# Own rows' output, up and down products of the second layer as three rounded products each

**Profiler page.** The page is one execution under the profiler, slowest core; times in us unless marked ns, Lnnn a source line. Parts: engine busy times, 40 slices in busy tenths (PEclk is TensorE's granted clock), DMA queues, the critical chain, the costliest instruction groups (busy, mean ns, idle before and its releaser), DMA issues.

```text
span 2338.2 us, 45854 instructions; the slowest of 8 cores (2323.7 to 2338.2 us)
## 1 busy us (share of the span) xinstructions
PE 2142.9 (92%) x19695; PEld 1861.7 (80%) x19695; DVE 1182.1 (51%) x2249; ACT 704.7 (30%) x1297; POOL 73.5 (3%) x133
## 2 busy tenths in 40 slices
PE   6899899898888987799999999999999999999887
PEld 4556666666566876598999999999999898778887
DVE  4236655566644977435644554455445853442412
ACT  5434443454434223313211111111121422342100
POOL 1000000000000200000000000000000000111000
PEclk8899999999878989899999999999999999999998
DMA  9210301204222220030111111111111023325685
GB/s 297 77 37 21 108 13 53 86 20 129 95 94 81 65 91 20 19 118 28 54 55 37 37 55 55 37 37 55 55 37 45 28 73 103 97 91 172 200 241 155
DMA packets 150381, 185.11 MB, mean 79 GB/s; under 512 B 4494, under 2 KB 139061, under 8 KB 149924
## 3 DMA queue, kind: packets, MB, share of 16 engines
q1 hardware_dynamic: 142712, 162.06, 22.0%
q0 software_dynamic: 6576, 19.48, 2.8%
q10 hardware_dynamic: 892, 0.65, 0.1%
HBM read 176.02 MB, written 6.14 MB: 78 GB/s over the span
## 4 chain that ended last, share of the span: by engine, by line
PE 72%; DVE 13%; issue 8%; ACT 5%; ACTq 1%; DMA 0%; POOL 0%; DVEq 0%; POOLq 0%
PE banks L976 69%; DVE x_buffer L1937 3%; PE banks L980 3%; DVE work L1931 2%; DVE mix_buffer L1931 2%; DVE w_lo L1931 2%; ACT work L2873 1%; DVE work L1937 1%; ACT L2873 1%; ACT x_buffer L2873 1%; DVE h_buffer L1937 1%; DVE h_buffer L1931 1%; ACTq L2886 1%; ACT mix_buffer L2876 0%; DVE work L1940 0%
## 5 line engine op out<-in xcount | busy, mean ns | idle before, releaser
L1937 DVE SCALAR_TENSOR_TENSOR x_buffer<-banks,modT,x_buffer 128x684 f32<-128x684 f32 (+2 forms) x408 | 234.4, 575 | 136.2 <-PE banks L976 124.7
L1931 DVE TENSOR_TENSOR work<-work 128x64 f32<-128x64 f32 (+7 forms) x210 | 113.1, 539 | 311.4 <-ACT work L2873 305.7
L976 PE MATMUL banks<-h_hi,w_hi 128*128 128x342 f32 (+1 forms) x1152 | 246.5, 322 | 8.5 <-DVE h_lo L1937 5.6
L976 PE MATMUL banks<-h_hi,w_lo 128*128 128x342 f32 (+1 forms) x1152 | 245.7, 321 | 0.0
L976 PE MATMUL banks<-h_lo,w_hi 128*128 128x342 f32 (+1 forms) x1152 | 245.7, 321 | 0.0
L976 PE MATMUL banks<-h_buffer,weight_ring 128*128 128x342 f32 (+1 forms) x672 | 229.3, 475 | 13.8 <-ACT h_buffer L2873 9.8
L976 PEld LDWEIGHTS banks<-h_hi,w_hi 128*128 128x128 f32 x1152 | 194.2, 189 | 12.3 <-issue 8.5
L2873 ACT ACTIVATE work<-banks 128x256 f32<-128x256 f32 (+5 forms) x134 | 65.8, 491 | 442.0 <-PE banks L976 438.8
L976 PEld LDWEIGHTS banks<-h_hi,w_lo 128*128 128x128 f32 x1152 | 194.9, 189 | 0.0
L976 PEld LDWEIGHTS banks<-h_lo,w_hi 128*128 128x128 f32 x1152 | 194.6, 189 | 0.0
L976 PEld LDWEIGHTS banks<-h_buffer,weight_ring 128*128 128x128 f32 x672 | 121.8, 194 | 77.3 <-issue 27.4
(11 more groups left out here) (315 smaller groups left out, 3134.8 us busy)
## 6 DMA issues: line engine op xcount, KB each, us to landing
weight_ring<-in_w_ada SPq DMA_DIRECT2D x48, 1024.0 KB, 5.5
weight_ring<-in_w_up SPq DMA_DIRECT2D x32, 1024.0 KB, 5.4
weight_ring<-in_w_down SPq DMA_DIRECT2D x32, 1024.0 KB, 5.1
weight_ring<-in_diff_w_qkv SPq DMA_DIRECT2D x12, 1024.0 KB, 5.7
weight_ring<-in_w_out SPq DMA_DIRECT2D x8, 1024.0 KB, 6.7
weight_ring<-in_w_in_ab SPq DMA_DIRECT2D x12, 512.0 KB, 5.9
x_spill<-x_buffer SPq DMA_DIRECT2D x1, 4112.0 KB, 24.7
x_buffer<-x_spill SPq DMA_DIRECT2D x1, 4112.0 KB, 13.8
```

The source lines that it names most:

```text
L976: return nc.tensor.matmul(out, lhsT, rhs, start=start, stop=stop)
L1931: do(v.tensor_tensor(out, x, y, op), *steps)
L1937: do(v.scalar_tensor_tensor(out=out, in0=x, scalar=s, in1=y, op0=o1, op1=o2), *steps)
```

**Old kernel.**

- median of 3 runs: 2360.28 us (2354.19 to 2361.72)
- the profiled execution's own time: 2340.18 us
- its span (slowest core, core 7): 2338.2 us
- PE matmul busy: 2142.9 us, 92%
- PE weight load busy: 1861.7 us, 80%
- VectorE busy: 1182.1 us, 51%
- ScalarE busy: 704.7 us, 30%
- stage of the own rows' products (first to last of them): 2165.5 to 2317.9 us

**Computes.**

```python
# layer 1, after the attention; o is (rows, 8 heads, 128)
o = (o * lax.rsqrt(jnp.mean(o * o, axis=-1, keepdims=True) + RMS_EPS)
     * W['diff_subln'].astype(F32) * (1.0 - LAMBDA_INIT))
x = x + g_m * (y @ W['w_out'][layer])                       # 1024 x 1024
h = rmsnorm(x, W['norm_mlp'][layer]) * (1.0 + sc_f) + sh_f
x = x + g_f * (jnp.square(jax.nn.relu(h @ W['w_up'][layer])) @ W['w_down'][layer])   # 1024 x 4096 x 1024
return rmsnorm(x, W['norm_f']), ..., v_rows                 # v_rows: the core's own value rows go out too
```

**Patch.** Each block of the own rows' output, up and down weights is now cast to w_hi by ScalarE and w_lo = w - w_hi is made by VectorE, into one of four pairs of buffers (in the places of the work, h and x buffers); the activations are split in the same way, and each f32 matmul becomes three fp32r ones. A ring slot is free once w_lo is made. The own value rows of the first three V blocks are picked out in the V tiles 10, 28 and 30, and those of the fourth where all four were picked before. The own rows' q product stays f32.

```diff
+OWN_VALUES = {10: 0, 28: 1, 30: 2}
...
+        self.ow = [[rounded(f"own_w_{n}{i}", buf, first + k * 2048, 2048)
+                    for k, n in enumerate(("hi", "lo"))]
+                   for i, (buf, first) in enumerate((("work", 12336), ("h_buffer", 0), ("h_buffer", 4096), ("x_buffer", 2048)))]
...
-        self.vown = self.hbuf[:, 7 * D:8 * D]
+        self.vown = self.xbuf[:, 0:D]
...
+                elif before is not None and before >= AT_OUT[1]:
+                    sp.wait_ge(*when("own_lo", before))
...
+        def own_split(n0, src, ready):
+
+            for n in range(n0, n0 + 4):
+                i = n_own[0]
+                n_own[0] += 1
+                hi, lo = (w.rearrange("p (k c) -> p k c", k=KT) for w in m.own_pair(n))
+                if i >= 4:
+                    pe.wait_ge(*when("own_free", i - 4))
+                pe.wait_ge(*when("own_lo", n))
+                for half in range(2):
+                    out, fs = banks[:, i % 4, half * TO:half * TO + TO], slice(half * P, half * P + P)
+                    for k in range(KT):
+                        if n == n0 and not half and k % 2 == 0:
+                            pe.wait_ge(*when(*ready, k // 2))
+                        mm(out, hi[:, k, fs], src[0][:, k, :], k == 0, False)
+                        mm(out, hi[:, k, fs], src[1][:, k, :], False, False)
+                        last = mm(out, lo[:, k, fs], src[0][:, k, :], False, k == KT - 1)
+                last.then_inc(*sig("pe", ("own_done", i)))
...
-        own_items(AT_OUT[1], 4, m.oo, ("o_normed",), True)
+        own_split(AT_OUT[1], m.own_in, ("oo_lo",))
         own_sums("mlp")
         for q in range(4):
-            own_items(AT_MLP[1] + 8 * q, 4, m.ho, ("own_h", "mlp", 3) if q else ("own_h", "mlp"), q == 0)
-            own_items(AT_MLP[1] + 8 * q + 4, 4, m.mo, ("own_hidden", q), True)
+            own_split(AT_MLP[1] + 8 * q, m.own_in, ("ho_lo",))
+            own_split(AT_MLP[1] + 8 * q + 4, m.own_hid, ("mo_lo", q))
...
+            if u in OWN_VALUES:
+                i = OWN_VALUES[u]
+                ve.wait_ge(*when("o_done", 2 * i + 1))
+                own_rows(m.vown[:, 256 * i:256 * i + 256], lambda c: m.V[:, i, c, :], CORES, ("v_rows", i))
...
+        def own_low(i):
+
+            n = AT_OUT[1] + i
+            if n < N_ITEMS:
+                hi, lo = m.own_pair(n)
+                ve.wait_ge(*when("own_hi", n))
+                tt(lo, m.slot(n), hi, ALU.subtract, ("own_lo", n))
...
-                hid = m.mo[:, 2 * k:2 * k + 2, :]
-                tt(hid, hid, hid, ALU.mult, ("own_hidden", q, k))
+                ks = slice(2 * k, 2 * k + 2)
+                tt(m.sqo[:, ks, :], m.mo[:, ks, :], m.mo[:, ks, :], ALU.mult)
+                ve.wait_ge(*when("mo_hi", q, k))
+                tt(m.own_hid[1][:, ks, :], m.sqo[:, ks, :], m.own_hid[0][:, ks, :], ALU.subtract, ("mo_lo", q, k))
+                own_low(i - 4 + 3)
...
+        def own_high(i):
+
+            n = AT_OUT[1] + i
+            if n < N_ITEMS:
+                ac.wait_ge(*when("weights_in", n))
+                if i >= 4:
+                    ac.wait_ge(*when("own_done", i))
+                elif i == 3:
+                    ac.wait_ge(*when("o_done", 5))
+                    ac.wait_ge(*when("v_rows", 2))
+                else:
+                    ac.wait_ge(*when("v_done", N_VT - 1))
+                cp(m.own_pair(n)[0], m.slot(n), ("own_hi", n))
```

More of the change, by code:

```diff
@@ L233 @@
               "o_sq_own o_summed_own o_std_own",
-    "own": "x_own h_own k_own v_own q_own own_done own_free own_squares own_summed own_std own_x own_h own_hidden own_relu",
+    "own": "v_rows own_hi own_lo oo_hi oo_lo ho_hi ho_lo mo_hi mo_lo x_own h_own k_own v_own q_own own_done own_free own_squares own_summed own_std own_x own_h own_hidden own_relu",
 }.items() for step in steps.split()}
@@ L521, in __init__ @@
                               for i, n in enumerate(("hidden_hi", "hidden_lo")))
+        self.ow = [[rounded(f"own_w_{n}{i}", buf, first + k * 2048, 2048)
+                    for k, n in enumerate(("hi", "lo"))]
+                   for i, (buf, first) in enumerate((("work", 12336), ("h_buffer", 0), ("h_buffer", 4096), ("x_buffer", 2048)))]
+        acts = [rounded(f"own_{n}", "mix_buffer", i * KT * TO, KT * TO).rearrange("p (k t) -> p k t", k=KT)
+                for i, n in enumerate(("in_hi", "in_lo", "hidden_hi", "hidden_lo"))]
+        self.own_in, self.own_hid = acts[0:2], acts[2:4]
         self.whi, self.wlo = ([rounded(f"w_{n}{s}", buf, first + i * 2048, 2048)
@@ L733, in pair, with own_pair @@
         return (n - AT_OUT[0]) % 2
+    def own_pair(self, n):
+        return self.ow[(n - AT_OUT[1]) % 4]
     def slot(self, n):
@@ L1334, in _, with own_items @@
         n_own = [0]
-        def own_items(n0, items, src, ready, by_pair=False):
+        def own_items(n0, items, src, ready):
             for n in range(n0, n0 + items):
@@ L1341, in own_items @@
                 pe.wait_ge(*when("weights_in", n))
-                if n == n0 and not by_pair:
+                if n == n0:
                     pe.wait_ge(*when(*ready))
@@ L1347, in own_items @@
                     for k in range(KT):
-                        if by_pair and n == n0 and not half and k % 2 == 0:
-                            pe.wait_ge(*when(*ready, k // 2))
                         last = mm(banks[:, i % 4, half * TO:half * TO + TO], m.wblock(n)[:, k, half * P:half * P + P],
@@ L2313, in beside_values, with values_own, own_input_low @@
                 cp(dst[:, :, OWN:TO], rep(src[:, :, 1], NS))
+        def values_own(i, *steps):
+            own_rows(m.vown[:, 256 * i:256 * i + 256], lambda c: m.V[:, i, c, :], CORES, *steps)
+        def own_low(i):
[4 more added lines that the diff above has]
+                tt(lo, m.slot(n), hi, ALU.subtract, ("own_lo", n))
+        def own_input_low(name, c):
+            ks = slice(4 * c, 4 * c + 4)
+            ve.wait_ge(*when(name + "_hi", c))
+            tt(m.own_in[1][:, ks, :], (m.oo if name == "oo" else m.ho)[:, ks, :], m.own_in[0][:, ks, :], ALU.subtract,
+               (name + "_lo", 2 * c), (name + "_lo", 2 * c + 1))
         ve.wait_ge(*when("v_done", N_VT - 1))
         beside_values()
+        own_low(0)
         ve.wait_ge(*when("os_ready", 0))
@@ L2321, in _ @@
         cp(m.oo[:, :, OWN:TO], banks[:, 7, 0:256].rearrange("p (h s) -> p h s", s=32)[:, :, 0:4], ("os_done", 0), ("oT_done",))
+        own_low(1)
         def scaled_outputs(heads, cols, *steps):
@@ L2330, in _ @@
             ve.wait_ge(*when("o_std_own", c))
-            scaled_outputs(slice(4 * c, 4 * c + 4), slice(0, OWN), ("o_normed", 2 * c), ("o_normed", 2 * c + 1))
+            scaled_outputs(slice(4 * c, 4 * c + 4), slice(0, OWN), ("o_normed", c))
+            if c:
+                own_input_low("oo", 0)
+        own_input_low("oo", 1)
+        own_low(2)
         n_own = [4]
@@ L2358, in own_norm @@
                 tt(m.ho[:, ks, :], m.ho[:, ks, :], m.sf[:, ks, :], ALU.add, ("own_h", step, k))
+                if k == 2:
+                    own_input_low("ho", 0)
+            if step == "mlp":
+                own_input_low("ho", 1)
         own_residual(m.g_m, "mlp")
         own_norm("mlp")
-        own_rows(m.vown.rearrange("p (q d) -> p q d", q=4), lambda c: m.V[:, :, c, :], CORES, ("v_own",))
+        values_own(3, ("v_own",))
         for q in range(4):
@@ L3319, in _, with own_input_high @@
         cp(m.qTs, m.qo[:, :, OWN:TO], ("qs_saved",))
+        def own_high(i):
[10 more added lines that the diff above has]
+                cp(m.own_pair(n)[0], m.slot(n), ("own_hi", n))
+        def own_input_high(name, c, *ready):
+            ks = slice(4 * c, 4 * c + 4)
+            ac.wait_ge(*when(*ready))
+            cp(m.own_in[0][:, ks, :], (m.oo if name == "oo" else m.ho)[:, ks, :], (name + "_hi", c))
         high = banks[:, 4, :].rearrange("p (h k) -> p h k", h=4)
@@ L3331, in _ @@
                 values_high(i + 1, 3)
+            if u == N_VT - 1:
+                own_high(0)
             for kind, x in SIDE[u]:
@@ L3369, in _ @@
             act(m.sqo[:, heads, 0:OWN], m.oo[:, heads, 0:OWN], ACT.Square, ("o_sq_own", c))
+        own_high(1)
         ready_for_log()
@@ L3380, in _ @@
             act(own[:, heads, :], own[:, heads, :], ACT.Exp, ("o_std_own", c), scale=-0.5)
+        for c in range(2):
+            own_input_high("oo", c, "o_normed", c)
+        for i in range(2, 4):
+            own_high(i)
         ready_for_log()
@@ L3388, in own_std @@
                 act(m.sqo[:, ks, :], m.xo[:, ks, :], ACT.Square, ("own_squares", step, k))
+                if step == "mlp" and k < 3:
+                    own_high(4 + k)
             ac.wait_ge(*when("own_summed", step))
@@ L3393, in _ @@
         own_std("mlp")
+        for c in range(2):
+            own_input_high("ho", c, "own_h", "mlp", 2 * c + 1)
+        own_high(7)
         ready_for_log()
@@ L3400, in _ @@
```

(6 more changed lines are left out.)

**Effect.** Run time went up by 9.8%.

The kernel became slower: 2588.43 us median of 4 runs, against 2361.0 us, median of 4, of the kernel before, a ratio of 1.098 with a 95% interval of 1.0961 to 1.0999. All eight cores behave alike: spans of 2573.5 to 2582.2 us, mean granted clock 0.882 to 0.889, where before it was 0.957 to 0.963.

The account below looks back on a forecast made before the run. TensorE was taken to bound the own-row stage: products 65 to 75 us more, about 15 us given back, splits 2 to 3 us and value rows up to 2 us added, 57 us slower in sum: 2417 us, range 2388 to 2436.

Parts of the forecast that it names:

- Slower, and paced by the load and not by the columns: Own-row stage: each product still loads 128x128 weights, a rounded load costing what an f32 one does; slower at chance 0.82.
- its 0.85 ns a column: Weight loads: 194 ns for 128 columns against 86 for 4 gave some 0.85 ns a column, 107 ns for 128.
- The price of a product, 111 to 117 ns: Own-row stage: each rounded product was to take 111 to 117 ns, 5.3 to 5.6 us a block of 48 records.
- The term of the sum, 192 to 202 us for 36 blocks: Own-row stage: rounded products of all 36 blocks were to take 192 to 202 us, 65 to 75 more.
- Slow clock as something given back: Own-row stage: waits for weights and the slow clock behind them were to go, giving back about 15 us.
- Splits and value rows, up to 5 us: Added: splits into the output and up products, 2 to 3 us; own value rows among V tiles, up to 2 us.
- The price of the f32 passes, 110 ns: Own-row stage before the change: 91 records in 10 us, 110 ns each, 3.52 us a block, 127 us for 36.
- The strongest other side: Own-row stage: load hides, 66 ns a product, transfers bound at 3.6 us a block, end near 2345 us; faster 0.14.

**Why the prediction was right and wrong.**

The main cause: each rounded product reloads a 128x128 weight block, which paces it, and TensorE ran those loads at 1.2 GHz for the whole stage of the own rows' output, up and down products. The 36 blocks have 48 products each, 1728, and each took 213.3 ns at a granted clock of 0.50: 368.6 us. Before, they were 1152 f32 passes (two to a matmul) of 112.5 ns at full clock, 129.6 us. By the forecast price of 111 to 117 ns, 62 to 73 us of the 239 more would be there at full clock too, and some 166 to 177 us are the clock's: an estimate, for no run showed this stream at full clock.

- **Slower, and paced by the load and not by the columns: right.** The prediction took some 107 ns for a load of 128 columns, from the difference between loads of 128 and of 4 columns (its 0.85 ns a column should be 0.87 by those two records, which makes 111), and said that rounded loads cost the same as f32 ones. Streaming 66 columns instead of 132 left the product at 213 ns and the stage at 379 us. 213.3 ns are 256 cycles at 1.2 GHz, and 107 to 111 ns are 256 to 267 cycles at 2.4 GHz: in cycles the price was near. The Trainium skill, on the page "TensorE: Matmul & The Clock Gate", section "LDWEIGHTS (loading the stationary operand)", gives a load as its columns divided by 1.2, 107 ns for 128. The 111 ns for each of 34 f32 loads at full clock in the kernel before agree with it; at the lower clock the trace shows twice that.
- **The price of a product, 111 to 117 ns: the step that failed.** It came from stretches at a granted clock of 1.00 and was carried into a stream of another shape. The term of the sum, 192 to 202 us for 36 blocks, measured 368.6. What the clock does follows what is streamed: with the 132 columns streamed twice behind each load, and the same pauses ahead, the clock returned to 1.00 and a product took 123 ns, 212 us for the 1728, near what was forecast for 132 columns. That version ended at 2438 us, where 2417 was forecast; the changed kernel, at half clock, took 2588.
- **Slow clock as something given back: wrong in sign.** The prediction read a granted clock of 0.66 after a wait for weights as a cost of that wait, which goes when the wait goes. The waits for weights, 7.4 us, did go, and what was not product time at the steady price fell from 23.6 us of the stage (153.2 less 129.6) to 10.4 (379.0 less 368.6), by 13.2 us where 15 were forecast. But the slow clock, meant to vanish, spread over the whole stage. The f32 stream recovers after a pause (0.66 in one window of 10 us, 1.00 in the next); the rounded one with 132 columns doesn't.
- **Splits and value rows, up to 5 us: the splits cost 4.2 us, the value rows nothing to be seen.** TensorE's waits for VectorE ahead of the first output product and of the first up product grew from 4.6 and 3.2 us to 6.1 and 5.9, where 2 to 3 us were forecast for the splits. The value product (V) with the norm after it, in which the value rows were to cost up to 2 us, took 0.8 us longer, and 1.5 us of longer wait is in that. With the splits kept and f32 matmuls in place of the three products, the stage took 147.8 us, less than the 153.2 before, so none of this made the kernel slow.
- **The price of the f32 passes, 110 ns: slightly low.** It is 10 us by the 91 records of a window, which also counts passes that began before it; the starts are 112.5 ns apart. That is 3 us of 127 and decides nothing.
- **The strongest other side looked the wrong way.** It was a load that hides, at 66 ns a product. The risk was a price above the forecast one, by a factor of two, and the range up to 2436 us left no room for it.

What the clock needs is not told apart further. Four streams behind loads of 128 columns stand in the traces of this case: 132 columns rounded (0.50), 66 columns rounded (0.50), 264 columns rounded (1.00), and 132 columns in f32 (1.00), a pass of which takes 220 ns at the lower clock, 264 cycles or two a column. The changed kernel shows two of them in turn: after 41 us of rounded products at 0.50, the 16 f32 passes of the norm ended with the clock at 1.00 on seven of the eight cores; then TensorE waited 5.9 us and the clock fell again. The same page of the Trainium skill, section "What's actually happening", says that the throttled state is the default and that activity releases it. The trace agrees so far as the clock fell in pauses in each of these kernels; but here it also stayed at 0.50 while TensorE's records filled 10.00 of 10 us. That 132 rounded columns at full clock would take 107 to 117 ns is an inference: no run here showed that stream at full clock.

**What to carry to other kernels.**

Price a product by the larger of its stream and its load, in cycles, and then ask separately which clock that stream will be granted: a price read at clock 1.00 holds only for a stream that keeps it there. The cycles are a lower bound: 264 rounded columns took 220.0 ns at 1.2 GHz, which is 264 cycles, but 122.8 ns at 2.4 GHz, which is 295. Splitting an f32 product into three rounded ones saved nothing where each 128x128 load served only 132 columns: the f32 form streams in two passes, 220 ns each at 1.2 GHz or 264 cycles, just above the 256 of the load (213.3 ns), so it wasted next to nothing to begin with, and at that clock three rounded products, 640 ns, are dearer than its two passes, 441 ns. When TensorE is busy in every slice and yet slow, read the clock row before looking for a wait.

**What the runs showed of the hardware that was not expected.**

TensorE stayed at 1.2 GHz through the products of a stage of 379 us while its records filled the time, with 132 and with 66 rounded columns behind each 128x128 load, on all eight cores; 16 f32 passes of 132 columns within it were followed by a clock of 1.00 on seven of the eight, for some 3 us. Streaming the same columns twice, work without use, brought the product from 213 to 123 ns and the stage from 379.0 to 224.6 us. The record of a load was 193 ns at full clock in that version and 333 ns at half clock in the changed one, less than twice, while the step between products, which is what is paid, was 123 and 213 ns.
